# Modulation products of the second block: where TensorE does them around the latent attention

### Which function is being tuned?

```python
    c_act = jax.nn.silu(c.astype(jnp.float32))
    for i in range(DEPTH_2):
        mod = (c_act @ ada_w[i].astype(jnp.float32) + ada_b[i].astype(jnp.float32)).astype(x.dtype)
        sh1, sc1, g1, sh2, sc2, g2 = jnp.split(mod, 6, axis=-1)
        h = modulate(rms_norm(x, norm_mix_g[i]), sh1, sc1)
...
def mla_mixer(h, cos, sin, w_down, q_a_g, kv_a_g, w_uq, w_ukv, q_norm_g, k_norm_g, w_o):
    lat = h @ w_down
    c_q = lat[..., :Q_LORA]
    c_kv = lat[..., Q_LORA:Q_LORA + KV_LORA]
    k_pe = lat[..., Q_LORA + KV_LORA:]
    q = (rms_norm(c_q, q_a_g) @ w_uq).reshape(B, S, MLA_HEADS, QK_HEAD)
    kv = (rms_norm(c_kv, kv_a_g) @ w_ukv).reshape(B, S, MLA_HEADS, QK_NOPE + V_HEAD)
...
    k_nope = rms_norm(kv[..., :QK_NOPE], k_norm_g[:QK_NOPE])
...
        s = jnp.einsum('bqhd,bkhd->bhqk', q_blk, k, preferred_element_type=jnp.float32) * scale
        p = jax.nn.softmax(s, axis=-1).astype(v.dtype)
        return jnp.einsum('bhqk,bkhd->bqhd', p, v)
...
    return o @ w_o
```

### What was edited?

Two sets of calls of `step()` are taken out of the projections: one after `mla_down` and four after `ukv`. In the attention the call stands after three of four jobs instead of one of three. The calls within `product_rows` and `copy_out` stay. Steps thus stand after jobs 0, 1, 2, 4, 5, 6, 8, 9 and 10 (before: 2, 5, 8 and 11), and VectorE's additions for the three groups are called after jobs 0, 5 and 10 (before: at the end of `ukv`, after the four calls behind it, and after job 11). The order of the loads is the same.

```diff
@@ tensor_program @@
             product_rows("mla_down", h_cols, KD, 448, step)
-            step()
             t.wait_ge(*at("lat_scaled"))
...
             product_rows("ukv", ckv_c, 1, 2048, step)
-            for _ in range(4):
-                step()
             t.wait_ge(*at("q_nope", 1))
...
-                if n % 3 == 2:
+                if n % 4 != 3:
                     step()
```

### What did one profiled run look like?

One profiled execution on the slowest core, in us unless ns is written; L12 is line 12 of the kernel. 1 busy time (PEld: TensorE's weight loads), 2 busy tenths in 40 slices (PEclk: granted clock), 3 DMA queues, 4 the chain that ended last, 5 costly groups with the idle time before them and its releaser, 6 DMA issues.

```text
span 1489.2 us, 15147 instructions
## 1 busy us (share of the span) xinstructions
PE 1312.6 (88%) x6180; PEld 665.7 (45%) x6180; DVE 557.2 (37%) x1247; ACT 278.2 (19%) x583; POOL 144.7 (10%) x189
## 2 busy tenths in 40 slices
PE   3999978899799989898899867599998799998897
PEld 1455325655333344333343332346443587655332
DVE  1385434633334143233243133333332443644223
ACT  2203522112101011011011031222111212203110
POOL 0000100002001101101010114100111000001110
PEclk9999989999789999999999988899999899999989
DMA  9935984748989999999999694966698920395993
GB/s 370 409 139 233 376 327 185 282 165 314 388 345 400 426 428 426 426 422 394 406 422 429 274 355 189 389 258 237 279 426 345 390 77 1 118 419 214 418 426 153
DMA packets 48588, 472.12 MB, mean 317 GB/s; under 512 B 11644, under 2 KB 11919, under 8 KB 21272
## 3 DMA queue, kind: packets, MB, share of 16 engines
q1 hardware_dynamic: 33080, 430.79, 70.3%
q0 software_dynamic: 14224, 36.29, 7.0%
q10 hardware_dynamic: 1200, 3.90, 0.7%
HBM read 466.42 MB, written 29.96 MB: 333 GB/s over the span
## 4 chain that ended last, share of the span: by engine, by line
PE 64%; DMA 19%; DVE 11%; ACT 2%; issue 2%; POOL 1%; SPq 0%; DVEq 0%; POOLq 0%; ACTq 0%
PE bank L575 25%; PE bank L806 18%; DMA weights<-in_up_one 9%; PE bank L842 8%; PE bank L976 5%; PE bank L580 4%; DMA work<-h_two,slot_ids 3%; PE bank L681 2%; DMA spare<-in_ada_b 2%; PE bank L985 2%; DMA weights<-in_mod_one_cols 2%; DMA work<-filter_nyquist 1%; DVE x L1553 1%; ACT work L2129 1%; DVE work L1263 1%
## 5 line engine op out<-in xcount | busy, mean ns | idle before, releaser
L806 PE MATMUL bank<-weights,work 128*64 128x512 f32 x1408 | 335.3, 604 | 11.0 <-DMA weights<-in_up_one 10.9
L806 PEld LDWEIGHTS bank<-weights,work 128*64 128x64 f32 x1408 | 113.2, 139 | 211.3 <-issue 193.0
L842 PE MATMUL bank<-weights,work 128*64 128x512 f32 x704 | 166.3, 624 | 12.6 <-ACT work L2231 12.4
L575 PE MATMUL bank<-work 64*128 64x128 f32 (+9 forms) x808 | 113.1, 301 | 10.1 <-DVE work L1878 4.3
L580 PE MATMUL bank<-ident,work 128*128 128x128 f32 x558 | 87.1, 293 | 37.6 <-DVE work L1262 18.0
L842 PEld LDWEIGHTS bank<-weights,work 128*64 128x64 f32 x704 | 54.7, 143 | 108.8 <-issue 108.8
L580 PEld LDWEIGHTS bank<-ident,work 128*128 128x128 f32 x558 | 64.9, 149 | 83.9 <-DVE work L1262 27.9
L1266 DVE SCALAR_TENSOR_TENSOR work<-bank,work,gates_row 128x512 f32<-128x512 f32 x64 | 47.9, 750 | 120.7 <-PE bank L842 120.6
L575 PEld LDWEIGHTS bank<-work 128*64 128x64 f32 (+2 forms) x808 | 68.2, 165 | 53.8 <-issue 26.0
L1585 DVE TENSOR_TENSOR work<-bank,work 128x512 f32<-128x512 f32 x16 | 11.1, 692 | 215.8 <-PE bank L806 215.8
L2220 ACT ACTIVATE work<-bank 128x512 f32<-128x512 f32 (+1 forms) x32 | 15.7, 491 | 401.4 <-PE bank L806 401.4
(11 more groups left out here) (308 smaller groups left out, 1381.8 us busy)
## 6 DMA issues: line engine op xcount, KB each, us to landing
weights<-in_gate_one SPq DMA_DIRECT2D x32, 2048.0 KB, 15.7
weights<-in_up_one SPq DMA_DIRECT2D x32, 2048.0 KB, 18.4
weights<-in_down_one SPq DMA_DIRECT2D x32, 2048.0 KB, 14.9
weights<-in_mod_two_cols SPq DMA_DIRECT2D x24, 2048.0 KB, 12.9
weights<-in_both_two SPq DMA_DIRECT2D x24, 2048.0 KB, 19.0
weights<-in_mod_one_cols SPq DMA_DIRECT2D x12, 2048.0 KB, 18.1
weights<-in_down_two SPq DMA_DIRECT2D x12, 2048.0 KB, 17.8
weights<-in_hy_in_cols SPq DMA_DIRECT2D x6, 2048.0 KB, 21.5
```

Source lines behind the costliest of these rows:

```text
L575: made = nc.tensor.matmul(out_ap, l, r, start=start and n == 0, stop=stop and n == len(pairs) - 1, skip_group_check=loose)
L806: made = nc.tensor.matmul(b[halves64[c], 0:width], cols[c][:, k, :], ws[:, k, :], start=k == 0, stop=k == KD - 1, skip_group_check=True)
L842: made = nc.tensor.matmul(b[halves64[c], :], m["act_cols"][j][:, ft, halves64[c]], wd[c][:, ft, hs], start=ft == 0, stop=ft == n_ft - 1, s ...
```

### What were the times without the change?

| | us |
|---|---|
| median of 3 runs | 1482.53 |
| lowest, highest | 1482.21, 1485.78 |
| profiled execution, its own time | 1490.99 |
| its span in the profile | 1489.2 |
| TensorE busy | 1312.6 (88%) |
| VectorE busy | 557.2 (37%) |
| ScalarE busy | 278.2 (19%) |
| GpSimd busy | 144.7 (10%) |

### What did the forecast say?

Between projections and scores, steps waiting for loads and VectorE's bias wait were taken to bound the layer. Terms: -21.7 + 9.3 - 1 + 1.5 = about -12 us, so 1482.5 - 12 = 1470.5 us, range 1465 to 1477.

### Faster or slower?

New time over old: 0.9909, so faster.

With the change the kernel took 1467.47 us (median of 20 runs, 1457.24 to 1477.15), against 1481.72 us of before in the same comparison (20 runs, 1472.74 to 1491.98). The ratio is 0.9909, 95% interval 0.9884 to 0.9935: 13.5 us less, between 9.6 and 17.2. A run that took over 1.5% more than the fastest of its kernel counts as slow and is left out of the ratios; the only one here is a run of 1480.91 us, one of four with the step after `mla_down` put back.

The account below looks back on a forecast made before the run.

Parts of the forecast that it names:

- The gain ahead of the attention: Between ukv and the scores: freeing the chain of the four steps and VectorE's bias wait gains about 21.7 us.
- 19.4 for the steps: After ukv: without the four steps waiting for loads, the transposes of q can start at 920.2, 19.4 us earlier.
- VectorE's share: Between the transposes of q and k: about 2.3 us of VectorE's bias wait beyond what ScalarE's squares need goes.
- late steps cost their loads, not their products: Ahead of the transposes of q: four steps wait for their 2 MB loads while the DMA engines are full.
- the step after mla_down lay in a wait: After mla_down: the removed step only fills a wait, so taking it out gives nothing.
- The cost in the attention: In the attention: +9.3 us for five more steps, -1 for covered waits, +1.5 for stalls.
- five more steps: In the attention: nine steps instead of four, about 1.86 us of TensorE each, cost 9.3 us more.
- waits that they would cover: In the attention: added steps cover some of TensorE's 0.44 us waits for VectorE, about 1 us in all.
- stalls on the bias: In the attention: the tight chain of store and next bias stalls the jobs, put at 1.5 us.
- The bias chain: In the attention: store issue to next bias takes 17.1 us; five jobs and four steps between additions, about 18 us.
- The strongest way to slower: In the attention: two bias waits of some 10 us, clock falls, steps take 3.3 us; about 1494 us; slower 0.02.

### Why was the prediction right, and where a term was off?

The forecast was 1470.5 us, 12 less than before, in a range of 1465 to 1477. Measured: 1467.47 us, ratio 0.9909 (0.9884 to 0.9935), that is 13.5 us less (9.6 to 17.2).

**The main cause.** In the kernel before, two waits of the modulation stood one beside the other in the chain that makes the keys ready: TensorE's four steps, whose 2 MB loads came one every 4.9 to 6.1 us, ahead of the transposes of q, and VectorE's wait of 23.19 us for the bias of group 1 ahead of the norm of k. The change takes out both, and the transposes of k start 21.3 us earlier, counted from the start of the uq products (38.39 instead of 59.72 us). That both had to go is shown: with VectorE's calls alone moved the transposes of k came 4.4 us earlier, 3.1 of them by VectorE's wait, and the kernel took 0.9974 of the time (0.9942 to 1.0007); with TensorE's steps alone moved they came 0.1 us earlier and it took 1.0001 (0.9969 to 1.0034).

**The gain ahead of the attention, forecast 21.7 us, was 21.3.** Its parts were 19.4 for the steps and 2.3 for VectorE's share. They came out as 18.4 (transposes of q at 29.11 instead of 47.47) and 3.0 (9.28 us from them to those of k instead of 12.25). The first is short because the one step that stays ahead of the transposes took 3.64 us, at the low clock, instead of 2.41.

**That late steps cost their loads, not their products, held.** With the four steps put back into the changed kernel the transposes of k came 10.4 us later, against 7.4 us of products, though only two of the four had to wait for their loads, and the kernel took 0.9945 of the time of before (0.9911 to 0.998) instead of 0.9909.

**That the step after mla_down lay in a wait, held.** With it put back the uq products started 19.94 us after those of mla_down, as in the kernel before, which has the step, and in the changed one, which hasn't; and the attention had one step fewer. Taking it out was, as far as these runs go, the losing part of the change: with it put back the kernel took 1460.8 us, 0.9806 of before (0.9755 to 0.9857, from three runs; a fourth took 1480.9 us). In the layer it is 9.3 us ahead of the changed kernel at the first expert product; the step itself is 1.9 of them, and 4.1 are the full clock over the transposes of k, the first scores and the step behind job 0, which isn't shown to come from the step.

**The cost in the attention was mis-sized.** The sum had +9.3 for five more steps, -1 for waits that they would cover and +1.5 for stalls on the bias: +9.8 us. The stretch from the transposes of k to the first products of the output projection grew by 13.5 (44.90 to 58.41), and in a second profile of the changed kernel by 14.7. The term that was missing is the granted clock: over the first scores and the step behind job 0 it was 0.66 instead of 1.00, and the rows there took 5.14 + 0.69 + 3.52 us where the same work at full clock takes 3.81 + 0.44 + 1.92, that is 3.2 us more; the transposes of k took 0.3 us more. The five steps cost 9.5, at the 1.9 us each that four more cost where the clock was full from the first scores on. The 1 us of covered waits didn't come: TensorE's waits for VectorE within the jobs are 2.3 us in all, before 2.5, with new ones of 0.55 and 0.79 us behind jobs 0 and 5. The 0.5 us that is left is about the wait behind job 0, so the stalls took 0.5 us and not 1.5. That VectorE's addition behind job 0 would explain the excess falls: with half of each step's products left out TensorE waited 0.54 us there at full clock.

The Trainium skill says (TensorE: Matmul & The Clock Gate, Part 1: The HAM clock gate) that the clock has two rates and that the number of matmuls run at the low one differs between runs of one kernel. The traces agree on both: the same step takes 1.92 or 3.52 us, and in the 20 runs of the changed kernel the mean granted clock lay between 0.952 and 0.967, with 1475.72 us at the one and 1457.93 us at the other. The mla_down products, behind code that is the same in every kernel here, started between 862.11 and 873.39 us into the span.

**The bias chain was rightly called tight.** From VectorE's addition behind job 0 (ended at 941.5 us) to its addition of group 1, which started at 958.76 when the bias had come, it is 17.2 us (forecast 17.1), and TensorE waited 0.79 us there, in the second profile 1.44. With steps of 1.06 us it waited 3.88.

**The strongest way to slower didn't come.** It had VectorE wait twice for some 10 us on the bias, the clock fall in those gaps and all nine steps take 3.3 us. VectorE did wait for the bias, 4.21 us, in the second profile 4.86, and the clock was low at the head of the attention, but no wait of TensorE for VectorE between jobs was longer than 1.44 us, and only one of nine steps took more than 1.93. Its price of 1494 us is no plain sum of its terms, either: two waits of 10 us lost in full and nine steps at 3.3 us come to about 1502.

**What stays open.** The timed gain, 13.5 us, and 18.3 when the changed kernel was timed again (11.3 to 25.2), is larger than what the profiles place in the layer: 9.1 and 9.7 us at the first expert product. The lower ends of the two intervals, 9.6 and 11.3 us, come near these. From the output projection to the first expert product, where the code is the same, the eight profiles differ by 3 us (46.9 to 49.9), so one profile each can't place such a rest. That the profile of before was a lucky one, with the clock at full over its scores, isn't likely: the kernel with TensorE's steps alone moved, which also waits long ahead of the transposes of k (12.19 us, before 10.29), has the same full clock and a stretch of 44.85 us against 44.90. Why the low clock lies over the first scores of the changed kernel isn't shown. It does so in both of its profiles and in the two others in which TensorE stood 6.95 us ahead of the transposes of k, and in none of the four in which it stood 7.22 us or more.

### What carries over to other kernels?

Work that is spread behind a critical chain should not stand where two engines each must finish a piece of it before the chain goes on: removing one of the two waits gave 0 to 3 us here, removing both 21. Price such a filler step by what it waits for at its place, here 4.9 us for its load against 1.9 us of products, and leave it where the engine idles anyway, as the step after mla_down did. Where steps are packed more densely, look for the slower chain that hangs on them, here the store and the next bias, 17 to 18 us a group.

### What did the runs show of the hardware that was not expected?

The low granted clock came back in dense work. In the kernel with VectorE's calls alone moved, behind 6.95 us of idle time, the transposes of k and about 3 us at full clock, TensorE was busy from 959 to 972.6 us without a gap and had a granted clock of 0.51. In the kernel with the step after mla_down put back, behind 7.22 us of idle time, the scores ran at full clock from their start, 5.4 us after the transposes of k had started. A longer idle time ahead of the same work did not make the clock over the scores worse: behind 10.29 and 12.19 us they ran at full clock, behind 6.96 us they didn't. One program's time spread over 20 us for the same code (1457.24 to 1477.15 us, at mean granted clocks of 0.966 and 0.954).
